# One decoder trunk step on eight cores: each 1 MB weight unit fetched as two 512 KB transfers, waited for half by half

## The chip, the cores and the metric

The kernel runs on 8 cores of one Trainium2 chip. All eight run the same program on different tokens and heads; no core waits for another. The metric is the device time of the slowest core in microseconds (us). A profile is one execution taken by the hardware profiler, and the page shows the slowest core of it, here core 3. The engines are TensorE (PE, with its weight loads PEld), VectorE (DVE), ScalarE (ACT), GpSimd (POOL) and SyncE (SP), which only issues transfers here.

## What is computed

One layer of a recurrent decoder, for 256 prompt tokens and 8 groups of 4 sample tokens that share all weights:

```
h = rmsnorm(x, norm_pre); p = split_cols(h @ w_in)
oa = s5(p.a_x)            # complex diagonal state space, associative scan, then a gated linear unit (w_glu)
ob = hgrn2(p.b_q, p.b_f, p.b_i)      # chunkwise gated linear attention
oc = gla(p.c_q, p.c_k, p.c_v, p.c_r)
od = rglru(p.d_x)         # causal convolution, gates, scan
oe = mem_attend(p.e_q, mem @ w_mem_k, mem @ w_mem_v)
branches = stack(o* * silu(p.*_g))
pb = einsum("ntcw,cwd->ntcd", branches, w_branch)
merged = sum(sigmoid(h @ w_merge) * pb)
x = x + rmsnorm(merged @ w_out, norm_post)
```

The model is 2048 wide, a branch 1024. The outputs are the new rows and the new states of all branches. All is float32.

## The kernel before

The weights are too large for the on-chip memory, and every core reads all of them once: `STREAM` is a list of 263 units of 1 MB (128 partitions by 2048 floats, that is 8 KB in each partition), in the order in which TensorE uses them. SyncE issues them one by one into a ring of `SLOTS = 6` buffers `raw[:, slot]`. From the seventh unit on it first waits until TensorE has finished the unit that held the slot (`units_done`, L570). Each slot has one semaphore `landed[slot]`, raised by 16 when the whole unit is there (L571).

The order of the work is written out by hand in `schedule()`: units, and between them the steps of the branches, with fillers (merge gates, branch outputs) spread by the table `SPREAD`. All engines walk the same list.

There are three sorts of units:

- 200 "own" units (`own_unit`, L1462): the weights are the moving operand against the core's own 36 tokens. A unit holds `n` slabs (2, or 4 for the narrow panel `cq`) of two 512-wide column halves; for each slab TensorE does two matmuls, 4 in a unit (8 for `cq`), and each shows as two records in the trace, so 8 records a unit.
- 44 "past" units (`past_unit`, L1478): all 260 tokens against 128 output columns, in two-part float arithmetic. ScalarE copies half a unit to `w_hi` (`split`, L958 to L964), VectorE subtracts to get `w_lo` (L1049), and TensorE does 24 matmuls on each half after `low` is raised. The copies run up to `AHEAD = 3` units ahead.
- 19 others for the memory attention (`ek`, `ev`, `kc`, `vc`, `eks`).

Before every unit TensorE waits for `landed` (L1501); ScalarE waits for it once, ahead of the first half of a past unit (L960). At the end come 16 own units `out0` and `out1`, then a norm over their result and the store of `out_y`.

Other transfers go through other queues: GpSimd loads parameters and stores states, ScalarE stores `out_mem_v` and `out_mem_k` (L835, L840). The S5 step cannot overwrite their buffer before both stores have landed (`kv_stored`, L858). The first loads of SyncE are the four quarters of `x` (L567), 520 KB each, with 4160 bytes in a partition.

The functions that the change touches:

Of the kernel before, what the change touches and what calls it, by code (L numbers as in the profile page):

```python
# [44 lines left out]
UNIT = 2048  # L45
SLOTS = 6
# [314 lines left out]
def build(nc, t):  # L361
    ctx = ExitStack()
    with ctx:
        def sb(name, shape, stack=ctx, dt=F32):
            return stack.enter_context(nc.sbuf_tensor(name, shape, dt))
# [3 lines left out]
        def S(name):  # L369
            if name not in sems:  # L370
                sems[name] = ctx.enter_context(nc.semaphore(name))
            return sems[name]


        raw = sb("raw", [P, SLOTS, UNIT])
# [120 lines left out]

        ps = ctx.enter_context(nc.psum_tensor("ps", [P, 8, 512], F32))

        landed = [S(f"landed{s}") for s in range(SLOTS)]
        units_done = S("units_done")  # L500
        side_done = {b: S(f"side_done{b}") for b in (5, 6, 7)}
        side_free = {b: S(f"side_free{b}") for b in (5, 6, 7)}

        def own_bank(name):
            return ps[:, OWN_TURN[name] % 2]
# [15 lines left out]
        def wait_freed(eng, item, b):  # L521

            eng.wait_ge(side_free[b], SIDE[item, b] + 1)

        def taken(name):

            if name in STAGED_BY_ACT:
                return S("staged_act"), STAGED_BY_ACT.index(name) + 1
            if name in STAGED_BY_DVE:
                return S("staged_dve"), STAGED_BY_DVE.index(name) + 1  # L530
            if name in MERGE_NO:
                return S("gated"), MERGE_NO[name] + 1
            return S("weighed"), BRANCH_NO[name] + 1
# [8 lines left out]
        def wait_turn(eng, name):  # L542

            eng.wait_ge(S("turn_taken"), TURN[name] + 1)
# [8 lines left out]
        def parts_of(u):  # L553

            return [(2 * SPLIT_NO[u] + a, raw[:, u % SLOTS, a * UNIT // 2:(a + 1) * UNIT // 2]) for a in range(2)]
# [7 lines left out]
        @block.sync  # L563
        def _(sp):
            for q in range(4):
                ks = slice(4 * q, 4 * q + 4)
                sp.dma_start(h[:, ks], t["x"][:, ks]).then_inc(S(f"x_landed{q}"), 16)  # L567
            for u, (kind, name, part, parts) in enumerate(STREAM):
                if u >= SLOTS:
                    sp.wait_ge(units_done, u - SLOTS + 1)  # L570
                sp.dma_start(raw[:, u % SLOTS], t[kind] if kind in ("eks", "kc", "vc") else t["w"][u]).then_inc(landed[u % SLOTS], 16)  # L571
            for p in range(2):
                sp.wait_ge(S("y_ready"), p + 1)
                sp.dma_start(t["out_y"][:, p], y[:, p]).then_inc(S("y_stored"), 16)
            sp.wait_ge(S("y_stored"), 32)
# [148 lines left out]
        def _(act):  # L724
            link = Chain(act, S("act_steps"))

            def f(out, in_, func, sem, **kw):
                act.activation(out, in_, func, **kw).then_inc(S(sem) if isinstance(sem, str) else sem, 1)  # L728
# [228 lines left out]

            def split(u):  # L958

                act.wait_ge(landed[u % SLOTS], (u // SLOTS + 1) * 16)  # L960
                for n, w in parts_of(u):
                    if n >= 2:
                        act.wait_ge(*(units_done, SPLIT[n // 2 - 1] + 1) if n % 2 else (S("halves_done"), n // 2))
                    f(w_hi[:, n % 2], w, ACT.Copy, "high")  # L964
# [10 lines left out]
            for place, item in enumerate(SCHEDULE):  # L975
# [4 lines left out]
                elif item[0] == "unit":  # L980
                    _, kind, name, part, parts = item
# [458 lines left out]
        def _(pe):  # L1440
            def mm(out, a, b, start=True, stop=True):
                return pe.matmul(out, a, b, start=start, stop=stop)  # L1442

            def claim(item):

                for b in banks_of(item):
                    if SIDE[item, b]:
                        pe.wait_ge(side_free[b], SIDE[item, b])

            def own_rows(name):  # L1450

                if name == "glu":
                    return z, (S("a_done"), 1)
                if name.startswith("out"):
                    return merged, (S("turn_taken"), TURN["acc1"] + 1)
                if name in BRANCH_NO:
                    x = name[1]
                    item = {"E": ("E", "oT", 0), "C": ("H", 0, "oT"), "B": ("H", 2, "oT")}.get(x)
                    return br[x], (side_free[7], SIDE[item, 7] + 1) if item else (S("d_out"), WT) if x == "D" else (S("a_out"), 1)
                return h_own, (S("h_own"), 1)  # L1460

            def own_unit(slot, name, part, parts):  # L1462
                rows, ready = own_rows(name)
                if part == 0:
                    pe.wait_ge(*ready)
                    n = OWN_TURN[name]
                    if n >= 2:
                        pe.wait_ge(*taken(OWN_ORDER[n - 2]))
                width = HALF // 2 if name == "cq" else HALF
                n = UNIT // (2 * width)  # L1470
                w = raw[:, slot].rearrange("p (k j c) -> p k j c", k=n, j=2)
                for k in range(n):
                    kt = part * n + k
                    for j in range(2):
                        ins = mm(own_bank(name)[ROWS * j:ROWS * j + ROWS, 0:width], rows[:, kt], w[:, k, j], kt == 0, kt == parts * n - 1)
                return ins
# [21 lines left out]
            def unit(u, item):  # L1498
                _, kind, name, part, parts = item
                slot = u % SLOTS  # L1500
                pe.wait_ge(landed[slot], (u // SLOTS + 1) * 16)  # L1501
                claim(item)
                first = item[:3] + (0,) + item[4:]
                if kind == "own":
                    ins = own_unit(slot, name, part, parts)
                elif kind == "past":
                    ins = past_unit(u, name)
                elif kind == "ek":

                    b = banks_of(first)[0]  # L1510
                    if part == 0:
                        wait_turn(pe, "eq")
                    w = raw[:, slot].rearrange("p (h c) -> p h c", h=HEADS_E)
                    for hd in range(HEADS_E):
                        own = slice(32 * hd, 32 * hd + 32)
                        ins = mm(ps[own, b], q_of["eq"][:, 2 * hd + part, 0:OWN_P], w[:, hd], part == 0, part == 1)
                elif kind == "kc":

                    w = raw[:, slot].rearrange("p (k m) -> p k m", m=N_MEM)
                    for d in range(2):  # L1520
                        for hd in range(HEADS_E):
                            own = slice(32 * hd, 32 * hd + 32)
                            ins = mm(ps[own, 5, N_MEM:2 * N_MEM], q_of["eq"][:, 2 * hd + d, OWN_P:ROWS], w[:, 2 * hd + d], d == 0, d == 1)
                elif kind == "vc":

                    w = raw[:, slot].rearrange("p (m h d) -> p m h d", m=2, d=HD)
                    for m in range(2):
                        for hd in range(HEADS_E):
                            own = slice(32 * hd, 32 * hd + 32)
                            ins = mm(ps[own, 5, N_MEM:2 * N_MEM], pT[:, 2 + m, own], w[:, m, hd], m == 0, m == 1)  # L1530
                elif kind == "ev":

                    if part == 0:
                        wait_freed(pe, ("E", "pmT", 3), 7)
                    w = raw[:, slot].rearrange("p (k h c) -> p k h c", k=2, h=HEADS_E)
                    for k in range(2):
                        kt = 2 * part + k
                        for hd in range(HEADS_E):
                            own = slice(32 * hd, 32 * hd + 32)
                            mm(ps[own, 5, 0:HD], pmT[:, kt, own], w[:, k, hd], kt == 0, kt == KT - 1)  # L1540
                        for hd in range(HEADS_E):
                            own = slice(32 * hd, 32 * hd + 32)
                            ins = mm(ps[own, 6, 0:HD], mT[:, kt, 0:OWN_M], w[:, k, hd], kt == 0, kt == KT - 1)
                else:
                    w = raw[:, slot].rearrange("p (k c) -> p k c", k=KT)
                    for k in range(KT):
                        ins = mm(ps[:, 7, 0:N_MEM], w[:, k], mT[:, k], k == 0, k == KT - 1)
                ins.then_inc(units_done, 1)
# [361 lines left out]
```

## Time and profile before

| | us |
|---|---|
| median of two runs | 960.94 (959.39 and 962.48) |
| the profiled execution | 956.14 |
| its span on core 3, from the first to the last instruction | 953.6 |
| spans of the eight cores | 942.9 to 953.6 |
| PE busy | 815.0 (85% of the span) |
| share of the 16 DMA engines taken by SyncE's queue (q1) | 86.4%, for 278.45 MB |

A busy share is of the engine's own time. The DMA share of a stretch is the mean busy share of the core's 16 DMA engines; at 1.00 every one of them has a packet under way all the time. A packet of a weight unit is one partition's row, 8 KB; each transfer has 16 small packets more, one per DMA engine, that raise its semaphore. PEclk is the granted clock of TensorE as a share of its full speed. In the chain, each line is what the next one waited for; a DMA line runs from the moment when the transfer was issued to its landing.

### The profile page before, as it was taken

The page shows a single profiled execution, that of the slowest core. Times are in us where ns is not written, and L with a number is a line of the kernel's source. Part 1 is how long each engine was busy: PE and PEld are TensorE (multiplying, and loading weights), DVE is VectorE, ACT ScalarE, POOL GpSimd, SP SyncE. Part 2 cuts the span into 40 slices and gives each one's busy share as a digit, 9 for nine tenths or more (in the row PEclk, how much of TensorE's full clock was granted, in tenths as well). Part 3 has the DMA queues.
Part 4 walks back from the last instruction along what each step waited for, and adds up shares of the span by engine and source line. Part 5 has one row for each costly group of instructions (what it writes and reads, how often), then busy time and mean ns, then how long its engine had stood idle before and what let it go on. Part 6 is the DMA issues. An engine that isn't in the chain of part 4 may idle for free.

```text
span 953.6 us, 12543 instructions; the slowest of 8 cores (942.9 to 953.6 us)
## 1 busy us (share of the span) xinstructions
PE 815.0 (85%) x5120; PEld 485.1 (51%) x5120; DVE 449.8 (47%) x839; ACT 257.0 (27%) x379; POOL 157.7 (17%) x353
## 2 busy tenths in 40 slices
PE   2688898978867679689986999999999999999865
PEld 1256564743323234266661667675577657774311
DVE  2733213119999999346761224422335641472300
ACT  3522211110010010134652134412325422552000
POOL 3254202704655550000001000000000000000000
PEclk9799999977887779999999999999999999999999
DMA  9999997987976976999999998897899979988996
GB/s 273 327 332 324 335 311 235 318 277 252 327 288 229 354 268 212 328 347 316 327 338 340 322 316 286 294 308 255 294 309 343 352 246 314 303 304 300 318 340 267
DMA packets 41672, 289.20 MB, mean 303 GB/s; under 512 B 4912, under 2 KB 5232, under 8 KB 7568
## 3 DMA queue, kind: packets, MB, share of 16 engines
q1 hardware_dynamic: 38736, 278.45, 86.4%
q0 software_dynamic: 2592, 9.71, 3.3%
q8 instruction: 40, 0.66, 0.3%
q10 hardware_dynamic: 288, 0.26, 0.1%
q14 instruction: 16, 0.13, 0.1%
HBM read 285.41 MB, written 2.98 MB: 302 GB/s over the span
## 4 chain that ended last, share of the span: by engine, by line
PE 58%; DMA 19%; DVE 15%; ACT 3%; issue 3%; SPq 0%; DVEq 0%; ACTq 0%
PE ps L1442 56%; DMA raw<-in_w 18%; DVE a_t L1007 5%; DVE a_t L1022 4%; DVE w_lo L1013 1%; ACT w_hi L728 1%; DVE a_t L1013 1%; DVE a_t L1010 1%; DMA out_mem_k<-kv_out 1%; PE ps L1730 1%; DVE a_h L1010 1%; ACT L728 0%; PE ps L1555 0%; ACT a_wb L728 0%; DVE a_wb L1019 0%
## 5 line engine op out<-in xcount | busy, mean ns | idle before, releaser
L1442 PE MATMUL ps<-raw,h_own 128*64 128x512 f32 (+1 forms) x1152 | 278.2, 626 | 22.2 <-DMA raw<-in_w 16.7
L1442 PE MATMUL ps<-h_hi,w_hi 128*128 128x260 f32 x704 | 204.1, 290 | 20.0 <-DVE w_lo L1013 19.8
L1013 DVE TENSOR_TENSOR w_lo<-raw,w_hi 128x1024 fp32r<-128x1024 f32 x88 | 106.9, 1256 | 212.2 <-ACT w_hi L728 212.1
L1442 PE MATMUL ps<-h_lo,w_hi 128*128 128x260 f32 x704 | 200.5, 285 | 0.0
L1442 PE MATMUL ps<-h_hi,w_lo 128*128 128x260 f32 x704 | 200.1, 284 | 0.0
L1442 PEld LDWEIGHTS ps<-raw,h_own 128*64 128x64 f32 x1152 | 80.6, 145 | 174.5 <-issue 143.2
L1442 PEld LDWEIGHTS ps<-h_hi,w_hi 128*128 128x128 f32 x704 | 133.9, 190 | 48.8 <-issue 48.7
L1442 PEld LDWEIGHTS ps<-h_hi,w_lo 128*128 128x128 f32 x704 | 134.3, 191 | 0.0
L1442 PEld LDWEIGHTS ps<-h_lo,w_hi 128*128 128x128 f32 x704 | 134.0, 190 | 0.0
L728 ACT ACTIVATE w_hi<-raw 128x1024 fp32r<-128x1024 f32 x88 | 87.8, 1048 | 56.6 <-DMA raw<-in_w 56.6
L1442 PE MATMUL ps<-raw,shelf 128*64 128x512 f32 x256 | 58.9, 599 | 1.5 <-issue 1.5
L585 POOL TENSOR_TENSOR a_p<-a_tab,st_turn 128x8 f32<-128x8 f32 (+6 forms) x112 | 56.4, 524 | 4.4
L1442 PE MATMUL ps<-raw,late 128*64 128x512 f32 (+1 forms) x176 | 39.3, 583 | 16.7 <-DMA raw<-in_w 15.9
L1022 DVE TENSOR_TENSOR_SCAN a_t<-st_mag,a_t 128x256 f32<-128x256 f32 x64 | 46.7, 791 | 0.6
L585 POOL TENSOR_TENSOR a_tab<-a_p 128x4 f32<-128x4 f32 (+6 forms) x112 | 44.6, 420 | 4.4
L848 ACT ACTIVATE late<-a_tab,st_turn 128x256 f32<-128x256 f32 x32 | 13.6, 496 | 103.8 <-POOL a_tab L585 103.8
L1007 DVE TENSOR_TENSOR a_t<-ps,a_tab 128x1024 f32<-128x1024 f32 x32 | 37.7, 1219 | 6.1 <-PE ps L1442 5.8
L728 ACT ACT_TABLE_LOAD x29 | 37.2, 1283 | 12.2 <-PE ps L1442 6.9
L1442 PE MATMUL ps<-a_us,a_wb 128*128 128x16 f32 x32 | 8.0, 372 | 36.7 <-DVE a_us L1007 35.9
L1442 PEld LDWEIGHTS ps<-raw,late 128*64 128x64 f32 (+1 forms) x176 | 10.6, 133 | 44.3 <-DMA raw<-in_w 30.3
L1442 PEld LDWEIGHTS ps<-raw,shelf 128*64 128x64 f32 x256 | 17.3, 136 | 30.4 <-issue 29.2
L582 POOL DMA_DIRECT2D out_hg_p<-g_v x2 | 1.5, 757 | 185.8 <-DVE g_v L1019 185.8
(289 smaller groups left out, 759.4 us busy)
## 6 DMA issues: line engine op xcount, KB each, us to landing
raw<-in_w SPq DMA_DIRECT2D x260, 1024.0 KB, 9.8
late<-in_x SPq DMA_DIRECT2D x4, 520.0 KB, 8.4
mem<-in_mem POOLq DMA_DIRECT2D x2, 1024.0 KB, 18.5
raw<-in_kc SPq DMA_DIRECT2D x1, 1024.0 KB, 11.7
raw<-in_vc SPq DMA_DIRECT2D x1, 1024.0 KB, 12.2
raw<-in_eks SPq DMA_DIRECT2D x1, 1024.0 KB, 10.2
a_tab<-in_d_w POOLq DMA_DIRECT2D x1, 1024.0 KB, 13.5
gates<-in_a_c POOLq DMA_DIRECT2D x1, 512.0 KB, 9.9
```

The lines of the kernel that those rows point to most:

```text
L582: pool.dma_start(dst, src).then_inc(S(name), 16)
L585: return pool.tensor_tensor(out, a, b, op)
L728: act.activation(out, in_, func, **kw).then_inc(S(sem) if isinstance(sem, str) else sem, 1)
L848: ins = act.activation(a_sin[:, :, s], a_tab[:, i % 2, :, s, 0:SEQ // 2], ACT.Copy, scale=st_turn[:, TURNS - 1, 1, 4 * i + s:4 * i + s + 1])
L1007: return dve.tensor_tensor(out, a, b, ALU.mult)
L1010: return dve.tensor_tensor(out, a, b, ALU.add)
L1013: return dve.tensor_tensor(out, a, b, ALU.subtract)
L1022: return dve.tensor_tensor_scan(out, a, b, 0.0, ALU.mult, ALU.add)
L1442: return pe.matmul(out, a, b, start=start, stop=stop)
L1730: ins = pe.transpose(ps[0:e - a, b, q * P:(q + 1) * P], past(q, a, e), ident)
```

## The change

Each unit is issued as two transfers, columns 0 to 1023 and 1024 to 2047 of every partition (4 KB of each partition's 8 KB row in DRAM). Each slot has two semaphores. For an own unit TensorE waits for the first half ahead of the unit and for the second ahead of its slab `n / 2`; for all other units it waits for both ahead of the unit. ScalarE waits for each half of a past unit ahead of its copy. A slot is freed as before, when TensorE has finished the whole unit.

```diff
-        landed = [S(f"landed{s}") for s in range(SLOTS)]
+        landed = [(S(f"landed{s}"), S(f"landed{s}_end")) for s in range(SLOTS)]
...
+        def wait_landed(eng, u, *halves):
+
+            for half in halves:
+                eng.wait_ge(landed[u % SLOTS][half], (u // SLOTS + 1) * 16)
...
-                sp.dma_start(raw[:, u % SLOTS], t[kind] if kind in ("eks", "kc", "vc") else t["w"][u]).then_inc(landed[u % SLOTS], 16)
+                src = t[kind] if kind in ("eks", "kc", "vc") else t["w"][u]
+                for half, cs in enumerate((slice(0, UNIT // 2), slice(UNIT // 2, UNIT))):
+                    sp.dma_start(raw[:, u % SLOTS, cs], src[:, cs]).then_inc(landed[u % SLOTS][half], 16)
...
             def split(u):
 
-                act.wait_ge(landed[u % SLOTS], (u // SLOTS + 1) * 16)
                 for n, w in parts_of(u):
+                    wait_landed(act, u, n % 2)
...
-            def own_unit(slot, name, part, parts):
+            def own_unit(u, name, part, parts):
+                slot = u % SLOTS
...
                 for k in range(n):
                     kt = part * n + k
+                    if 2 * k == n:
+                        wait_landed(pe, u, 1)
...
-                pe.wait_ge(landed[slot], (u // SLOTS + 1) * 16)
+                wait_landed(pe, u, *((0,) if kind == "own" else (0, 1)))
...
-                    ins = own_unit(slot, name, part, parts)
+                    ins = own_unit(u, name, part, parts)
```

## Rows read from the trace of the kernel before

**Rows 1.** The head of the page: span and cores.
```profile
span 953.6 us, 12543 instructions; the slowest of 8 cores (942.9 to 953.6 us)
```

**Rows 2.** Windows of core 3 by stage (columns in the first line).
```profile
core 3: us, PE busy (x) PEld busy (x) DVE busy (x) ACT busy (x) POOL busy (x), PEclk, DMA share, GB/s
7.00:125.00 118.00, 88.97 (x530) 56.92 (x532) 46.58 (x75) 35.32 (x48) 36.65 (x74) 0.91 1.00 328
...
358.00:525.00 167.00, 142.37 (x942) 82.43 (x942) 93.81 (x238) 57.91 (x93) 5.68 (x12) 0.97 0.95 316
525.00:890.00 365.00, 354.32 (x2418) 241.55 (x2416) 144.67 (x217) 127.42 (x168) 4.12 (x6) 1.00 0.90 303
890.00:946.00 56.00, 40.83 (x182) 12.32 (x180) 6.11 (x12) 2.17 (x4) 1.50 (x2) 1.00 0.98 341
```

**Rows 3.** The chain that ended last, core 3: start us, us, what.
```profile
101.48 13.21 DMA raw<-in_w
114.71 1.06 ACT w_hi L728
115.80 1.24 DVE w_lo L1013
117.17 9.38 PE ps L1442 x56
...
195.76 10.02 DMA out_mem_k<-kv_out
...
507.12 17.36 DMA raw<-in_w
524.53 3.63 PE ps L1442 x8
...
945.84 1.96 PE ps L1442 x8
```

**Rows 4.** Windows of core 3: one own unit at 524.5, and 400 to 425 us.
```profile
524.50:528.20 3.70, 3.67 (x9) 0.89 (x10) 0.00 (x0) 0.00 (x0) 0.00 (x0) 0.54 0.99 321
...
400.00:425.00 25.00, 17.91 (x98) 11.24 (x95) 9.61 (x21) 6.98 (x10) 0.00 (x0) 0.93 0.99 346
```

**Rows 5.** DMA queues of core 3 from 400 to 500 us: packets, MB, share of 16 engines.
```profile
DMA packets 4633, 33.34 MB, mean 333 GB/s; under 512 B 539, under 2 KB 539, under 8 KB 596
...
q1 hardware_dynamic: 4538, 33.02, 97.9%
```

**Rows 6.** DMA queues of core 3 from 7 to 17 us (q1: x).
```profile
q1 hardware_dynamic: 324, 1.40, 47.2%
```

**Rows 7.** DMA queue of GpSimd, core 3, 64 to 74, then 78.5 to 88.5 us.
```profile
q0 software_dynamic: 144, 0.52, 16.4%
...
q0 software_dynamic: 144, 0.52, 15.4%
```

**Rows 8.** The same two windows of core 2, then of core 3.
```profile
280.00:290.00 10.00, 7.06 (x22) 3.35 (x24) 8.81 (x22) 0.00 (x0) 6.37 (x23) 0.53 0.30 114
440.00:450.00 10.00, 9.94 (x68) 7.36 (x66) 6.00 (x11) 6.75 (x10) 0.00 (x0) 1.00 1.00 382
...
280.00:290.00 10.00, 4.31 (x22) 1.15 (x16) 9.83 (x14) 1.71 (x4) 4.05 (x5) 0.95 1.00 392
440.00:450.00 10.00, 10.00 (x76) 5.53 (x74) 4.44 (x15) 0.83 (x3) 0.00 (x0) 1.00 0.92 271
```

**Rows 9.** DMA issues of SyncE (KB, us to landing); nanoseconds of an issue: min/median/max.
```profile
raw<-in_w SPq DMA_DIRECT2D x260, 1024.0 KB, 9.8
...
L571 SPq DMA_DIRECT2D raw<-in_w x260: 327/328/1111, 2.6 to 932.3; - x130
```

**Rows 10.** Waits of SyncE's queue, core 3: us in total, times, longest.
```profile
SPq L571 <- PE ps L1442: 835.9, 257, 22.2
```

**Rows 11.** Timeline of PEld, core 3: weight loads across the border of two own units.
```profile
894.44 0.14 PEld L1442 LDWEIGHTS ps<-raw,shelf 128*64 128x64 f32 x2 [0.28 <-issue]
894.87 0.14 PEld L1442 LDWEIGHTS ps<-raw,shelf 128*64 128x64 f32 x2 [0.28 <-issue]
```

## The prediction

> **What bounds the kernel now.** The head of the page gives the span, 953.6 us on the slowest core [rows 1]; with 2.5 us around it that is the profiled execution's 956.14 us, 4.8 us under the median of the two runs (960.94). The windows by stage come next, because the bound changes on the way [rows 2]. From 7 to 125 us the DMA share is 1.00 at 328 GB/s, so weights set the pace. From 358 to 525 us the share is 0.95 at 316 GB/s. From 525 to 890 us PE is busy for 354 of 365 us and the share falls to 0.90: TensorE sets the pace there. From 890 to 946 us the share is 0.98 at 341 GB/s, and PE is busy for only 41 of 56 us. Between 125 and 358 us neither holds throughout; the chain runs mostly through VectorE's S5 scans. Where a stretch is saturated its length is bytes over rate, and nothing that a consumer does sooner shortens it. I count 118 x 1.00 + 167 x 0.95 + 56 x 0.98 = 332 us of saturated stream.
>
> The chain of waits then shows where a stretch bound by transfers hands over to one bound by an engine, since only there can an earlier start be kept. In rows 3 there are four such places: a past unit that lands at 114.7 us and is copied (1.06), subtracted (1.24) and only then multiplied, at 117.17; a store, `out_mem_k`, that takes 10.02 us to land and holds the S5 step; an own unit that lands at 524.5; and the last own unit, at 945.84, with only the final norm behind it.
>
> **What the change does, part by part.** Bytes, slots and the moment at which a slot comes free are as before. The full pace is 333 GB/s [rows 5], so a 1.049 MB unit takes 3.15 us, and a first half lands 1.57 us ahead of the whole.
>
> *The past unit at 114.7.* Before, PE starts 2.46 us after landing. With halves, ScalarE can copy the first half 1.57 us ahead, PE could start at 114.71 - 1.57 + 2.46 = 115.60, after the second half is in, and the second half's copies are done by 117.2, while PE works on the first. Worth 1.57 us; bounds 0 (halves land together) and 1.57. There are 44 past units, but the others stand inside a saturated stretch or where PE is late anyway.
>
> *The own unit at 524.5.* It takes 3.63 us [rows 3], at a granted clock of 0.54, mostly the lower level of 1.2 GHz, after a wait for transfers [rows 3, 4]. Half of it, 1.8 us, goes ahead, limited by the lead of 1.57 us. Worth 1.57; bounds 0 and 1.57.
>
> *The last unit.* 1.96 us [rows 3]; half of it, 0.98 us, moves ahead of the landing. Worth 0.98; bounds 0 and 0.98.
>
> *The store at 195.76.* Its small packets share the DMA engines with the weight packets. If a small packet waits for a number of weight packets, these are now half as long and the 10.02 us become 5; if it waits for bytes, nothing changes. No row tells these apart, so the bounds are 0 and 5 and I take the middle, 2.5.
>
> Sum of gains: 1.57 + 1.57 + 0.98 + 2.5 = 6.6 us, between 0 and 9.1.
>
> *Issue.* 263 more issues at 0.33 us (median; 1.1 at most) are 86 us of SyncE [rows 9]. Behind each waits only the next issue, and the queue sits 836 us waiting for free slots [rows 10], so they cost 0; a second half is 0.33 us later, within the time its first half needs. Uncovered, at a slot freed into an empty queue, one would cost 0.33 us.
>
> *The added wait in an own unit.* 200 of them, on PE. Queued behind each are the second slab's two matmuls and then everything of PE's. Before the change a wait on `landed` stands at every border of two units already; where it is satisfied the weight loads pass the border at their usual step, 0.43 us [rows 11]. So 0; with 0.01 us each, the resolution of the rows, 2 us.
>
> *Packets.* This is the term that could turn the sign. The weight rows become 4 KB: 128 data packets and 16 semaphore packets more in each unit. Nearest rows: the weights from 400 to 500 us hold each of 16 engines for 97.9% of 100 us to move 33.02 MB, 21.1 GB/s an engine [rows 5]. The loads of x are the closest to the new transfers, 520 KB of 4160-byte rows from the same queue: 47.2% of 160 engine-us for 1.40 MB, 18.5 GB/s, 12% worse [rows 6]. Two GpSimd loads of 4 KB rows took 16.4% and 15.4% of 160 us for 0.52 MB, that is 19.8 and 21.1 GB/s: 6% worse and equal [rows 7]. But what fills an engine's time at 333 GB/s is not the engine alone: in 10 us in which core 2 moved only 114 GB/s, core 3 moved 392 with the same 8 KB packets, and when core 2 moved 382, core 3 was down to 271 [rows 8]. The two draw on one source, and an engine has some 15% in hand (333 of 392), more than any of these packet costs. So the cost lies between 0 and 12% of the pace; nearest are the two 4 KB loads, 3% in the mean, of which the slack should hide most: I take 1%, 3.3 us of the 332.
>
> The Trainium skill has a rule against such a change: "DMA: Bandwidth & Descriptors", section "Rules for kernel authors", wants at least 1 MiB in a DMA for full bandwidth, and its section "Anatomy of one DMA — SWDGE (gpsimd) path" fits 2.0 us of fixed cost for each. By that fit one transfer after another would take an estimated 4.4 us a unit before and 6.4 us after, 526 us more in all. This case's trace already goes below it: units land 3.15 us apart, each 9.8 us after its issue [rows 5, 9], so about three are under way and the fixed part is covered.
>
> *Sum:* -6.6 + 3.3 = -3.3 us: 952.8 for the profiled execution, 957.6 against the median.
>
> **The rivals.** *Covered anyway (0.20).* The 16 engines drift, so a first half is complete only when its last engine is through, little before the whole; and the store does not change. Then the gains are near 0 and the packets cost 1%: 960.9 + 3.3, about 964, or 975 where the packets cost 4%. For it: rows 9 give only the moment of the last engine. Against it: the same queue serves all 16 in order.
>
> *Slower: the pace of x (0.15).* If a small packet's extra cost is not hidden by the shared source, the stream runs at 0.88 of its pace. The 332 us become 377, 45 more; the stretch from 525 to 890, which needs 303 GB/s [rows 2], gets 293 and takes 12 more; with the gains 960.9 + 45 + 12 - 6.6 = 1011. It passes 2% (19 us) where the pace loses over 7%. For it: rows 6, the only 520 KB transfers of this queue. Against it: there GpSimd's small loads ran beside them, and rows 8. The Trainium skill's 1 MiB rule, above, points this way.
>
> *Faster: a better pace (0.13).* Shorter packets could let the two cores share better. Rows 4 show 346 GB/s over 25 us with 8 KB packets, 4% over 333; the 332 us would lose 12.5, with the gains 960.9 - 19 = 942. The Trainium skill, same page, section "iDMA fabric — 4 AXI ports for 8 engines, asymmetric across TPBs", reports about 702 GB/s for two cores that stream 4 KiB rows; at 351 each the estimate is 937. No run here shows it with 4 KB rows.
>
> **How the numbers follow.** The forecast, small gains that reach the end less a small cost, gets 0.52, with 948 to 962 as its own range. The range of all is 944 to 982: it leaves out most of the slower case and the far end of the faster one. Measurements of this kernel tell about 2% from no change. Faster by over 2% (under 942) takes half of the faster case, 0.07, and a little of the forecast: 0.08. Slower by over 2% (over 980): 0.13 of the slower case and 0.01 of the covered one, 0.14. The rest, 0.78, is no change.
>
> **What would show it.** After: q1 with 38736 + 263 x 144 = 76608 packets and 526 issues of 512 KB; saturated windows at 330 GB/s or more (under 310: the slower rival; over 345: the faster one); in the last stretch each unit as two pieces of 4 records, the second starting within 0.2 us of a landing and the last ending 1 us after it; PE 0.9 us, not 2.46, behind the whole unit where a past unit was late; `out_mem_k` in 5 to 10 us. If PE's time in 525 to 890 grows, the added waits are not free. A DMA share under 0.9 in the first 125 us would mean that SyncE cannot issue fast enough, and I would be wrong on the issues.

## The result and the profile after

The change makes the kernel slower: 982.7 us median against 959.2 for the kernel before, a ratio of 1.0245 (95% interval 1.0216 to 1.0274). The forecast was 957.6 us with a range of 944 to 982.

The windows of the changed kernel, over the same stretches as [rows 2] (slowest core of this profile: core 5):

```profile
7.00:125.00 118.00, 84.34 (x480) 52.40 (x480) 44.06 (x72) 34.98 (x45) 34.85 (x74) 0.88 0.97 295
...
358.00:525.00 167.00, 141.87 (x924) 83.41 (x926) 102.22 (x258) 59.70 (x94) 5.68 (x12) 0.94 0.96 306
525.00:890.00 365.00, 348.09 (x2370) 236.64 (x2368) 139.34 (x206) 125.55 (x164) 4.12 (x6) 0.99 0.94 301
890.00:946.00 56.00, 46.12 (x202) 15.83 (x200) 10.84 (x23) 5.54 (x9) 1.50 (x2) 0.94 0.99 316
```

The last two columns are what to read, DMA share and GB/s. The DMA engines are about as busy as before (0.94 to 0.99 of the time in these stretches, 0.90 to 1.00 before) and move less: 295 for 328 GB/s in the first stretch, 316 for 341 in the last. The DMA queues from 400 to 500 us say the same [rows 5]:

```profile
DMA packets 8732, 31.81 MB, mean 318 GB/s; under 512 B 984, under 2 KB 984, under 8 KB 8725
...
q1 hardware_dynamic: 8405, 30.60, 96.7%
```

The chain that ended last, after (start us, us, what), at the places of [rows 3]:

```profile
125.67 1.07 ACT w_hi L735
126.76 1.24 DVE w_lo L1020
128.13 9.38 PE ps L1449 x56
...
206.87 7.54 DMA out_mem_k<-kv_out
...
556.33 1.06 ACT w_hi L735
...
915.09 17.20 DMA raw<-in_w
...
968.92 1.10 PE ps L1449 x4
```

Each line stands later than before by what was lost up to there. The past unit is copied at 125.67 instead of 114.71 us: 11.0 us lost in the first saturated stretch. The copy that opens the long stretch of TensorE is at 556.33 instead of 540.61: 15.7. The last transfers leave at 915.09 instead of 897.22: 17.9. The last piece of work starts at 968.92 instead of 945.84: 23.1. (Cores 5 and 3 are compared; the eight spans go from 966.1 to 975.9 us, before from 942.9 to 953.6.) The loss grows where transfers set the pace, and by only some 2 us while TensorE does (from 15.7 to 17.9).

### The profile page after: what moved, and what is told of

Same layout as the page of the kernel before. It is cut to its first block, busy times and chain, and to the rows that moved or that the text cites. A ratio compares the mean times of both kernels' runs of the same rounds, so it can differ in the third digit from the quotient of the medians.

```text
span 975.9 us, 12908 instructions; the slowest of 8 cores (966.1 to 975.9 us)
## 1 busy us (share of the span) xinstructions
PE 828.4 (85%) x5120; PEld 487.8 (50%) x5120; DVE 451.4 (46%) x839; ACT 259.5 (27%) x379; POOL 155.6 (16%) x353
## 4 chain that ended last, share of the span: by engine, by line
PE 52%; DMA 24%; DVE 16%; ACT 4%; issue 3%; SPq 1%; DVEq 0%; ACTq 0%
PE ps L1449 49%; DMA raw<-in_w 23%; DVE a_t L1014 5%; DVE a_t L1029 4%; DVE w_lo L1020 2%; ACT w_hi L735 1%; SPq L578 1%; DVE a_t L1017 1%; DVE a_t L1020 1%; DMA out_mem_k<-kv_out 1%; PE ps L1740 1%; DVE a_h L1017 1%; DVE a_wb L1026 1%; ACT L735 1%; ACT a_wb L735 0%
## 5 line engine op out<-in xcount | busy, mean ns | idle before, releaser
L735 ACT ACTIVATE w_hi<-raw 128x1024 fp32r<-128x1024 f32 x88 | 89.9, 1053 | 73.3 <-DMA raw<-in_w 73.0
L1449 PE MATMUL ps<-raw,late 128*64 128x512 f32 (+1 forms) x176 | 48.6, 670 | 18.7 <-DMA raw<-in_w 17.8
```

## The experiments

Percentages are ratios of medians to the kernel before in the same comparison. The change bundles four things: a second transfer per unit, rows of 4 KB instead of 8, rows of a half that lie 8 KB apart in DRAM, and waits by halves. Four kernels, e1 to e4, were to tell these apart.

**e1: one transfer, 4 KB rows.**

```diff
-        "w": np.stack([units[name][part] for _, name, part, _ in STREAM]),
+        "w": np.stack([units[name][part].reshape(P, 2, UNIT // 2).swapaxes(0, 1) for ...]),
-    sp.dma_start(raw[:, u % SLOTS], ... t["w"][u]).then_inc(landed[u % SLOTS], 16)
+    sp.dma_start(raw[:, u % SLOTS].rearrange("p (h c) -> p h c", h=2), t["w"][u].rearrange("h p c -> p h c")).then_inc(...)
```

> The kernel before with one change: the 260 weight units lie in DRAM as two blocks of 512 KB, and a unit is still one transfer of 1 MB with one semaphore, but of 256 rows of 4 KB instead of 128 of 8 KB. No half is waited for. Theory P (the shorter packet costs: 128 more data packets a unit): most of the change's +2.45% stays, +1.5 to +3% on the kernel before, and saturated windows fall from 333 to about 320 GB/s. Theory T (the second transfer costs: its issue on SyncE, its 16 semaphore packets): within 0.5% of before. Theory S (4 KB pieces at a stride of 8 KB are read badly from DRAM): within 0.5% too, as each block is read through.

Measured: +0.29% (0.11 to 0.46). The short packet as such is not the cause. Its DMA queues from 400 to 500 us, with nearly as many packets as the change, and 327 GB/s where the change had 318:

```profile
DMA packets 8463, 32.68 MB, mean 327 GB/s; under 512 B 498, under 2 KB 498, under 8 KB 8457
```

**e2: two transfers, cut by partitions, 8 KB rows.**

```diff
-    sp.dma_start(raw[:, u % SLOTS], ...).then_inc(landed[u % SLOTS], 16)
+    for half in range(2):
+        rows = slice(half * P // 2, (half + 1) * P // 2)
+        sp.dma_start(raw[rows, u % SLOTS], src[rows]).then_inc(landed[u % SLOTS][half], 16)
```

> The kernel before with each unit as two transfers of 512 KB, cut by partitions (64 rows of 8 KB each), two semaphores, and both waited for ahead of the unit. Packets stay 8 KB; issues and semaphore packets are as many as in the change. Theory P: within 0.5% of before. Theory T: +1.5 to +3%. Theory S: within 0.5%.

Measured: +27.5% (26.7 to 28.2), which none of the theories had. From 400 to 500 us:

```profile
DMA packets 3591, 23.42 MB, mean 234 GB/s; under 512 B 686, under 2 KB 686, under 8 KB 784
```

So this cut had a cost of its own, and e2 could not tell what a second transfer costs. That is taken up by e14.

**e3 and e12: the change, each half without gaps in DRAM.** The two halves of a unit lie one behind the other, 512 KB each; all else is the change. (The three units `eks`, `kc` and `vc` come from tensors of their own and keep the change's gaps, here and in the padded kernels that cut units.)

```diff
+        "w": np.stack([units[name][part].reshape(P, 2, UNIT // 2).swapaxes(0, 1) for ...]),
-    sp.dma_start(raw[:, u % SLOTS, cs], src[:, cs])...
+    sp.dma_start(raw[:, u % SLOTS, cs], t["w"][u, half])...
```

> The changed kernel, with the two halves of a unit in DRAM one behind the other, so that each half transfer reads 512 KB without gaps. Theory S: the loss goes, -0.5 to +0.5% on the kernel before. Theories P and T: as the change, +2 to +3%.

> The same kernel as e3, beside e10 and e11 on one chip: -0.1 to -0.4% on the kernel before.

Measured: -0.20% (-0.33 to -0.06), and -0.20% (-0.33 to -0.06) again in e12. The loss is gone, and the rest of the change is a small gain. The windows 25 to 125 and 400 to 500 us, of the change (core 5) and then of e12 (core 6), the slowest core of each:

```profile
25.00:125.00 100.00, 77.49 (x464) 47.74 (x464) 38.87 (x64) 27.76 (x38) 33.22 (x69) 0.89 0.96 293
400.00:500.00 100.00, 89.98 (x542) 57.28 (x538) 56.18 (x139) 43.42 (x69) 1.02 (x2) 0.95 1.00 318
```

```profile
25.00:125.00 100.00, 83.61 (x526) 53.17 (x528) 43.49 (x71) 30.79 (x42) 35.59 (x69) 0.91 1.00 327
400.00:500.00 100.00, 93.51 (x584) 62.21 (x586) 63.56 (x159) 51.86 (x80) 0.00 (x0) 0.97 1.00 332
```

Same transfers, same packets, same waits; only the addresses differ, and 293 and 318 GB/s become 327 and 332. Core 5 is the slowest of the change: over all eight cores it read 293 to 321 GB/s (mean 305) from 25 to 125 us, e12 327 to 332 (329), the kernel before 324 to 335 (329). From 400 to 500 us the means are 322, 330 and 332.

SyncE's issues can be judged by the same pair. In the change one took 431 ns in the middle and 6.1 us at most, where [rows 9] had 328 ns and 1.1 us:

```profile
L578 SPq DMA_DIRECT2D raw<-in_w x520: 327/431/6111, 3.0 to 954.0; - x174
```

In e12 the line is nearly the same, in a kernel that is faster than before:

```profile
L578 SPq DMA_DIRECT2D raw<-in_w x520: 327/432/5365, 3.0 to 929.0; - x174
```

**e4: the change, waiting for both halves.** Ahead of every unit and of the first copy both semaphores are waited for.

```diff
             def split(u):

+                wait_landed(act, u, 0, 1)
                 for n, w in parts_of(u):
-                    wait_landed(act, u, n % 2)
...
-                    if 2 * k == n:
-                        wait_landed(pe, u, 1)
...
-                wait_landed(pe, u, *((0,) if kind == "own" else (0, 1)))
+                wait_landed(pe, u, 0, 1)
```

> The changed kernel, its two transfers as they are, but both halves waited for ahead of every unit and ahead of ScalarE's first copy, as the kernel before did. If the half-by-half waits gain what was forecast (about 4 us at hand-overs), it is 0.3 to 0.6% slower than the change, +2.8 to +3.1% on the kernel before. If the waits in mid-unit themselves cost, it is faster than the change, under +2%. If the loss is all in the transfers and the waits do nothing: +2.45%.

Measured: +3.28% (2.94 to 3.62), against +2.45% of the change (in another comparison). The waits by halves are a gain, of some 0.8% here; e10 measures it beside its partner.

**e5 to e8: which stride costs.** The rows of every unit are padded in DRAM, with bytes that are never read; transfers and waits are those of the change (of the kernel before in e8).

```diff
-        "w": np.stack([units[name][part] for _, name, part, _ in STREAM]),
+        "w": np.stack([np.pad(units[name][part], ((0, 0), (0, PAD))) for ...]),   # PAD 1024, 2048, 64; 2048 in e8
```

> The changed kernel, with each unit's rows 12 KB apart in DRAM instead of 8 KB (4 KB of padding that is never read). The contiguous halves took the loss away, so something in reading 4 KB pieces with gaps costs. Theory G (gaps as such: a piece of 4 KB out of a longer row is read at a worse rate): the loss stays, +2 to +3% on the kernel before. Theory A (a stride of a power of two: all pieces of a half fall on the same part of the source): 12 KB is none, the loss goes, -0.5 to +0.5%.

> The changed kernel, rows 16 KB apart (8 KB of padding). Theory G: as the change, +2 to +3%. Theory A: pieces of 4 KB now fall on a quarter instead of a half of the source's parts, the loss at least doubles, +5% or more.

> The changed kernel, rows 8448 bytes apart (256 bytes of padding). Theory G: as the change, +2 to +3%. Theory A: the pieces drift over all parts within 32 rows, so most of the loss goes, under +1%.

> The kernel before, one transfer of 1 MB a unit with 8 KB rows, but the rows 16 KB apart in DRAM. Theory G: gaps cost here too, +1 to +3%. Theory A: 8 KB out of 16 are again half of the parts, +2% or more. If neither: the loss belongs to two transfers that take turns on the two halves of one row, and this one is within 0.5%.

Measured: rows 12 KB apart -0.02% (-0.30 to 0.26); 16 KB +2.41% (2.15 to 2.67); 8448 bytes +1.36% (1.10 to 1.62); whole 8 KB rows 16 KB apart +0.12% (-0.07 to 0.32). Theory G falls: e5 and e8 have gaps of 8 KB, twice the change's, and neither loses. That two transfers take turns on one row falls too, since they do so in e5. Theory A misses at e6, where the loss should have doubled and is the change's own, and at e8; at 8448 bytes it expected under 1%.

**e9: 24 KB, and e13: 12 KB and 256 bytes** (PAD 4096 and 1088).

> The changed kernel, rows 24 KB apart in DRAM (16 KB of padding), which is no power of two but an even number of 4 KB blocks. Theory A (power of two, as 8 and 16 KB lost and 12 KB did not): within 0.5% of before. Theory O (all 4 KB pieces of one half begin in blocks of the same parity, even for the first half and odd for the second; 12 KB rows alternate): the loss is back, +2 to +3%.

> The changed kernel, rows 12544 bytes apart in DRAM (12 KB and 256 bytes). Rows alternate between even and odd 4 KB blocks as at 12 KB, but start at any multiple of 256 bytes in them, as the 8448-byte rows did, which lost 1.4%. If starting off a 4 KB border costs by itself: +1 to +1.5% on the kernel before. If the 8448-byte rows lost because neighbouring rows still lie in blocks of one parity for long runs: within 0.4%.

Measured: 24 KB +1.95% (1.69 to 2.22), a little under the band but clear of 0; 12544 bytes -0.17% (-0.30 to -0.05). What the losing strides have in common is that they are even numbers of 4 KB: all rows of a half begin in 4 KB blocks of one parity. With 12 KB they alternate; an 8 KB row covers both kinds. Theory O was put up after e5 to e8, and e9 and e13 are its two tests; it fits the change, e5, e6, e9, e13 and the contiguous halves. (Blocks are counted from the start of the weight tensor; no run shows where that lies in DRAM.) Starting off a 4 KB border costs nothing (e13). At 8448 bytes 16 rows in a row begin in blocks of one parity before it turns, and rather more than half of the loss is left; that this is the reason was argued, not tried.

**e10: e3 with both halves waited for ahead.** The edit is that of e4.

> The kernel with contiguous halves (e3), with both halves waited for ahead of every unit and of ScalarE's first copy. What it loses against e3 is what the half-by-half waits gain with the stream at full pace: forecast 4.1 us, so +0.1 to +0.4% on the kernel before, as the single transfer of 4 KB rows had (+0.3%). If the second transfer costs more than the gap to that run shows, above +0.5%.

Measured: +0.42% (0.25 to 0.58), 959.4 us where e12 beside it took 953.6. The waits by halves are worth 5.8 us at full pace; 4.1 were forecast.

**e14: two transfers, of the even and of the odd partitions.** The edit is against e2.

```diff
-        rows = slice(half * P // 2, (half + 1) * P // 2)
+        rows = slice(half, P, 2)
```

> Two transfers of 512 KB a unit with 8 KB rows as in e2 (+27%), but one of the even partitions and one of the odd ones instead of the lower and the upper 64; both waited for ahead of the unit. If e2 lost because each transfer wrote into one half of the partitions: under +5%. If 64-row transfers of 8 KB rows lose wherever their rows go (4 packets an engine, then a semaphore): +20% or more.

Measured: -0.03% (-0.20 to 0.14). From 400 to 500 us, beside e2's 234 GB/s:

```profile
DMA packets 5058, 33.00 MB, mean 330 GB/s; under 512 B 1025, under 2 KB 1025, under 8 KB 1046
```

So the second transfer, its issue and its 16 semaphore packets cost nothing measurable in sum, and e2 lost because each of its transfers wrote to 64 neighbouring partitions. e14 also reads other addresses than e2, every second row of 8 KB, but that is not the reason: e3 reads 512 KB without gaps, as e2 does, and loses nothing.

**e11: only some units halved.** The 44 past units and the 8 of `out1` as in e3, the others whole with 8 KB rows.

> Only the 44 past units and the 8 units of out1 are fetched as two transfers (from contiguous halves in DRAM) and waited for by halves; the other 211 stay whole, with 8 KB rows. If the gains sit at hand-overs into past units and at the end, and 4 KB packets cost 0.3% over all units: -0.3 to -0.7% on the kernel before, better than e3. If the gains come from own units in mid-stream: 0 to -0.2%.

Measured: -0.25% (-0.39 to -0.11), 953.2 us. That lies between the two bands, so it does not tell where the gains sit. It is faster than the kernel before and than the change, but not than e12 (953.6) by anything that can be told.

## Why the prediction missed

*The step that failed is "Packets".* It asked what 4 KB rows cost a DMA engine, bounded that by 0 and 12% of the pace and took 1%, 3.3 us, because of the slack of [rows 8]. It never asked where in DRAM the rows of one half lie. The change reads every second 4 KB, so all rows of a transfer begin in blocks of one parity, and the pace fell: in the mean of eight cores from 329 to 305 GB/s early and from 330 to 322 later, e12 against the change, at a DMA share of 0.96 or more. The loss of 7 and 2.5% lies inside the step's 0 to 12%, but by luck, as that bound came from another cause; what failed is the 1%. In time it is 2.65%, from -0.20 to +2.45%, some 25 us.

That the source slows down, and not a core's own engines, is seen in the change itself. Cores 0 and 1, the same 10 us:

```profile
290.00:300.00 10.00, 4.10 (x20) 1.98 (x18) 9.79 (x21) 1.71 (x4) 2.43 (x8) 0.79 1.00 399
290.00:300.00 10.00, 10.00 (x38) 2.90 (x34) 8.92 (x11) 0.60 (x1) 9.29 (x19) 0.73 0.38 112
```

With the same 4 KB rows core 0 moved 399 GB/s while core 1 moved only 112, no less than the 392 of [rows 8]. Only where both draw is there less to be had: in the windows of 10 us in which both cores of a neighbouring pair (0 and 1, 2 and 3, and so on) are at a DMA share of 0.98 or more, a pair moved 632 to 635 GB/s in the mean, against 653 to 660 before and 652 to 660 in e12. So the engines did have the slack, and it was no help.

The 4 KB rows by themselves are what the step was about. e1, which has them alone, lost 0.29%, 2.8 us, where 3.3 were put down. That looks right, but in e1 the store lands sooner too, in 7.4 us for 10.0 on the slowest cores; if that is kept to the end, the rows alone cost an estimated 5.4 us (2.8 + 2.6).

*The rivals.* The slower rival had the right place (saturated stretches, a lost pace), and its sign, windows under 310 GB/s, came in two of the three stretches (295 and 306), but its mechanism was wrong. It blamed size, after the loads of x [rows 6]; but e1 has its packets, e14 its 512 KB transfers, e3 both, and none loses more than 0.3%. The Trainium skill's rule of at least 1 MiB per DMA ("DMA: Bandwidth & Descriptors", section "Rules for kernel authors") is likewise not what decided: e14 and e12 use 512 KB, and with several transfers under way they hold 330 and 332 GB/s. "Covered anyway" falls by e4 and e10: waiting for both halves costs time. The better pace was not seen: 332 GB/s in e12, 333 before.

*Past units.* In the change ScalarE's second copy shows when the second half came (timeline of ScalarE):

```profile
125.67 1.06 ACT L735 ACTIVATE w_hi<-raw 128x1024 fp32r<-128x1024 f32 x1 [5.65 <-DMA raw<-in_w]
126.95 1.06 ACT L735 ACTIVATE w_hi<-raw 128x1024 fp32r<-128x1024 f32 x1 [0.22 <-DMA raw<-in_w]
```

TensorE starts at 128.13, 1.2 us behind the whole unit instead of 2.46. The step's 1.57 came out as 1.3; in e12, at full pace, TensorE starts 0.75 us behind the whole unit, a gain of 1.7.

*The own unit at 524.5.* The last own unit ahead of the stretch that TensorE bounds is on the chain of the change too. Once its second half is there, TensorE works for 10.76 us until ScalarE's copy that opens the stretch can follow; in e10, once the whole unit is there, for 11.60 (chains of core 5, the change and then e10):

```profile
545.26 10.76 PE ps L1449 x116
```

```profile
529.35 11.60 PE ps L1449 x120
```

That is 0.84 us, where 1.57 was forecast. The term was priced from a unit at a granted clock of 0.54; here the clock was 1.00, and half a unit takes about 1 us.

*The last unit.* The timeline of TensorE at the end of the change:

```profile
966.44 1.08 PE L1449 MATMUL ps<-raw,late 128*64 128x512 f32 x4 [0.20 <-DMA raw<-in_w]
967.67 1.08 PE L1449 MATMUL ps<-raw,late 128*64 128x512 f32 x4 [0.15 <-DMA raw<-in_w]
968.92 1.08 PE L1449 MATMUL ps<-raw,late 128*64 128x512 f32 x4 [0.17 <-DMA raw<-in_w]
```

Pieces of four records, each started by a landing, and 1.10 us from there to the end of the unit where 1.96 were [rows 3]: 0.86 gained, 0.98 forecast.

*The store.* 7.54 us for 10.02 on the slowest cores, a gain of 2.5 as forecast, but by luck: that was only the middle between two bounds, and over all eight cores the store took 8.6 to 10.0 us before and 7.5 to 9.4 in the change, 9.6 and 8.5 in the median. It comes mostly with the 4 KB packets, not with the waits: 7.0 to 8.2 us in e1 and 6.0 to 7.5 in e10, which wait for the whole unit. Part of it comes with two transfers of 8 KB rows as well: 7.4 to 8.7 in e14.

*The sum.* Without the stride the change is e12: -1.7 us in medians where -3.3 were forecast. The waits by halves were put at -4.1 us and measured -5.8 (e10 to e12). Rows, second transfer and store together were put at +0.8 (3.3 - 2.5) and measured +4.1 (before to e10), so two misses partly cancel. Of the 5.8 the three places above show 1.7, 0.8 and 0.9 in the traces; where the rest is gained was not located.

*Issues and added waits* cost what was forecast: nothing that can be measured (e14, and e12's issues beside its time), although an issue can now hold SyncE for over 5 us. In the stretch that TensorE bounds, from the first to the last transposition of `g_v` in the state steps, the view of that line gives, for the kernel before, then e12, then the change, all on core 3:

```profile
L1730 PE MATMUL ps<-const,g_v x32: 270/273/329, 643.6 to 857.1; 128*128 128x128 f32 x16, 128*96 128x128 f32 x16
```

```profile
L1740 PE MATMUL ps<-const,g_v x32: 270/273/329, 631.7 to 845.2; 128*128 128x128 f32 x16, 128*96 128x128 f32 x16
```

```profile
L1740 PE MATMUL ps<-const,g_v x32: 270/273/329, 654.9 to 872.4; 128*128 128x128 f32 x16, 128*96 128x128 f32 x16
```

The range after the durations is the first and the last start. From 643.6 to 857.1 are 213.5 us; in e12, with the added waits, 213.5 as well; in the change 217.5, since at the lower pace weights are late here too: two weight transfers, landing at 731.2 and 753.4 us, are on this core's chain, and none before or in e12. Over all eight cores it is 213.5 to 215.1 before, 213.5 to 215.0 in e12 and 215.2 to 219.9 in the change. So the waits cost nothing that shows, and this stretch was covered only by a pace that the change lost.

## What to carry to other kernels

When a transfer is cut, write down the addresses that each piece reads and the partitions that it writes, not only its size and row length: half rows at a stride of an even number of 4 KB cost 2 to 2.5% here, and laying the halves one behind the other in DRAM, or padding the rows by 4 KB, gave it all back. Slack in a core's own DMA engines protects against costs of those engines, not against a slower source; without a row at the new address pattern such a term has no measured bound. Waiting by halves is a real but small gain, 0.6% here, and halving 52 of the 263 units gave as much as halving all (e11, -0.25% and -0.20%).

## What the runs showed of the hardware

- 4 KB rows at strides of 8, 16 and 24 KB lose 2.5, 2.4 and 2.0% of this kernel's time, at 12 KB, at 12544 bytes and without gaps nothing; 8448 bytes lose 1.4%. From 25 to 125 us the pace fell most, from 329 to 305 GB/s in the mean of eight cores; why less from 400 to 500 us (332 to 322) stays open. A core whose neighbour drew little still reached 399 GB/s at the 8 KB stride. Which part of the chip stands behind it no run shows. The Trainium skill ("DMA: Bandwidth & Descriptors", section "Latency and other measured facts") tells of a like loss for strides from 512 KiB on, which 4 KB of padding ended, at a stride of 4 MiB, and 192 bytes did not. These runs agree as to the padding, 12 KB against 8, at strides far below; but 256 bytes of padding took back nearly half.
- Two transfers of 64 neighbouring partitions each ran at 234 GB/s, two of every second partition at 330. The Trainium skill (same page, section "Rules for kernel authors") says of transfers to disjoint halves of the partitions that they serialize and one should not bother. Here halves of neighbouring partitions did not only gain nothing, the kernel became 27% slower; halves of alternate partitions, as disjoint, cost nothing (-0.03%).
- A store of 128 KB beside the weight stream took 8.6 to 10.0 us to land, by core, when the weights came in 8 KB packets (before), and 7.0 to 8.2 when they came in 4 KB packets, 1 MB a transfer as before (e1).
